# Gate products in tiles of 128 columns woven behind every chunk of a gated recurrence, with its decay weights loaded ahead

## The diff under test

Gate weights pass through two slots of 128 columns instead of one of 256, and a gate tile is issued in four pieces of two products instead of two halves of four. The recurrence yields after every chunk instead of every second, and twice instead of once after each of three earlier stages of a half. At each yield one gate piece is issued, and behind every second piece one step of the modulation. The first two blocks of decay weights of each direction are loaded ahead. ScalarE alone empties the banks of queries, values and transposed keys; the loads for the lower bounds are issued before the query products, and the arithmetic on them after. The logarithm is taken for one half of the heads at a time, and the transposes of the keys wait for the keys alone.

```diff
-def transposes(core, jobs, ident, who=None):
+def transposes(core, jobs, ident, who=None, ready=False):
...
-    products(core, len(jobs), fill, take, who or turns)
+    products(core, len(jobs), fill, take, who or turns, ready=ready)
...
-def log_decays(core, I, hT, bounds, z, k, d):
+def log_decays(core, I, hT, bounds, z, k, d, early):
...
-    for c in range(0, D, W):
+    for j, c in enumerate(range(0, D, W)):
         s = slice(c, c + W)
-        dense(core, hT, KT, SEQ, I["w_in"], (OFF_ZB if d else OFF_ZF) + c, W,
-              lambda e, tt, col, n, ps: e.activation(z[:, tt, s], ps, ACT.Sigmoid), who=lambda i: "s")
+        dense(core, hT, KT, SEQ, I["w_in"], decay_columns(d) + c, W,
+              lambda e, tt, col, n, ps: e.activation(z[:, tt, s], ps, ACT.Sigmoid), who=lambda i: "s", early=early[j:j + 1])
...
-    act.wait_ge(step.sem, step.n)
-    act.activation(z[:, :, :], z[:, :, :], ACT.Ln).then_inc(step.sem, step.one())
+    return step.n
...
             with core.scope() as sb2:
                 lower_bounds(core, I, sb2, bounds)
-                dense(core, hT, KT, SEQ, I["w_in"], OFF_Q, D,
-                      lambda e, ct, t0, n, ps: copy(core, e, qT[:, ct, t0:t0 + n], ps), transposed=True, early=early)
-            dense(core, hT, KT, SEQ, I["w_in"], OFF_I, D,
-                  lambda e, tt, col, n, ps: copy(core, e, v[:, tt, col:col + n], ps))
+                dense(core, hT, KT, SEQ, I["w_in"], OFF_I, D,
+                      lambda e, tt, col, n, ps: copy(core, e, v[:, tt, col:col + n], ps), who=by_scalar)
+            decay_weights = prefetch(core, KT, I["w_in"], decay_columns(0), D)
...
-                log_decays(core, I, hT, bounds, z, k, d)
+                keys_ready = log_decays(core, I, hT, bounds, z, k, d, decay_weights)
+                if d == 0:
+                    decay_weights = prefetch(core, KT, I["w_in"], decay_columns(1), D)
+
+                def logarithms(h0):
+                    half = z[:, :, h0 * P:(h0 + HB) * P]
+                    act.wait_ge(step.sem, keys_ready)
+                    act.activation(half, half, ACT.Ln).then_inc(step.sem, step.one())
+                    return step.n
...
+                        if h0 == 0:
+                            logs_ready = logarithms(0)
+                        pe.wait_ge(step.sem, keys_ready)
                         transposes(core, [(kt[:, hh, :], [k[:, t, hc + hh * P:hc + hh * P + P] for t in range(NT)])
-                                          for hh in range(HB)], C["ident"])
+                                          for hh in range(HB)], C["ident"], lambda i: "s", ready=True)
+                        pe.wait_ge(step.sem, logs_ready)
...
                         products(core, HB, fill, take, lambda i: "s", ready=True)
+                        if h0 == 0:
+                            logs_ready = logarithms(HB)
+                        yield True
                         yield True
...
-                            if i % 2:
-                                yield True
+                            yield True
...
+    tiles = [(j, off, ct) for j, off in enumerate((OFF_GB, OFF_ZGB, OFF_ZGA)) for ct in range(KT)]
+    slots = [w[:, :, i * P:i * P + P] for i in range(2)]
+
+    def load(n):
+        if n >= 2:
+            sp.wait_ge(summed.sem, n - 1)
+        _, off, ct = tiles[n]
+        here = landed[n % 2]
+        weight_load(slots[n % 2], I["w_in"], KT, off + ct * P, P)(sp).then_inc(here.sem, here.sixteen())
+
+    load(0)
+    load(1)
+    for n, (j, _, ct) in enumerate(tiles):
+        for k0 in range(0, KT, PIECE):
+            yield True
...
+            for k in range(k0, k0 + PIECE):
+                ins = pe.matmul(bank[:, :], slots[n % 2][:, k, :], hT[:, k, :], start=k == 0, stop=k == KT - 1)
+        ins.then_inc(summed.sem, summed.one())
+        if n + 2 < len(tiles):
+            load(n + 2)
...
+def beside_recurrence(gates, conditions):
+
+    more = [True, True]
+    while any(more):
+        for _ in range(2):
+            if more[0]:
+                more[0] = next(gates, 0)
                 yield True
+        more[1] = more[1] and next(conditions, 0)
...
                 weave(gated_recurrence(core, I, C, hT, oT, spare, query_w, query_landed, spilled),
-                      gate_products(other, I, hT, w, rows, gates), modulation(other, I, C, mod_dram))
+                      beside_recurrence(gate_products(other, I, hT, w, rows, gates), modulation(other, I, C, mod_dram)))
```

More of the change, by code:

```diff
@@ L1029, in merge_groups, with decay_columns @@
               lambda e, ct, t0, n, ps: copy(core, e, ya[:, ct, t0:t0 + n], ps), transposed=True, early=early)
-def log_decays(core, I, hT, bounds, z, k, d):
+def decay_columns(d):
+    return OFF_ZB if d else OFF_ZF
+def log_decays(core, I, hT, bounds, z, k, d, early):
     nc = core.nc
-    dve, act = nc.vector, nc.scalar
+    dve = nc.vector
     step = core.step
     W = core.ring[0].shape[2]
-    for c in range(0, D, W):
+    for j, c in enumerate(range(0, D, W)):
         s = slice(c, c + W)
-        dense(core, hT, KT, SEQ, I["w_in"], (OFF_ZB if d else OFF_ZF) + c, W,
-              lambda e, tt, col, n, ps: e.activation(z[:, tt, s], ps, ACT.Sigmoid), who=lambda i: "s")
+        dense(core, hT, KT, SEQ, I["w_in"], decay_columns(d) + c, W,
+              lambda e, tt, col, n, ps: e.activation(z[:, tt, s], ps, ACT.Sigmoid), who=lambda i: "s", early=early[j:j + 1])
         dve.wait_ge(core.emptied_s.sem, core.emptied_s.n)
@@ L1057, in lower_bounds @@
     top = sb("top", [P, 2, D])
[L1058 to L1061, removed]
+    dve.wait_ge(core.landed.sem, core.landed.n)
     dve.tensor_tensor(top[:, :, :], bounds[:, :, 0], bounds[:, :, 1], ALU.max).then_inc(step.sem, step.one())
@@ L1105, in gated_recurrence @@
             core.load(lower[:, :, :], dram(I["masks"], 0, [[P, P], [4 * P * P, 2], [1, P]]))
+            for d, src in enumerate((I["lb_fwd"], I["lb_bwd"])):
+                for j in range(2):
+                    load_rows(core, bounds[:, d, j, :], src, j * D, D)
+            by_scalar = lambda i: "s"
+            dense(core, hT, KT, SEQ, I["w_in"], OFF_Q, D,
+                  lambda e, ct, t0, n, ps: copy(core, e, qT[:, ct, t0:t0 + n], ps), transposed=True, who=by_scalar,
+                  early=early)
             with core.scope() as sb2:
                 lower_bounds(core, I, sb2, bounds)
-                dense(core, hT, KT, SEQ, I["w_in"], OFF_Q, D,
-                      lambda e, ct, t0, n, ps: copy(core, e, qT[:, ct, t0:t0 + n], ps), transposed=True, early=early)
-            dense(core, hT, KT, SEQ, I["w_in"], OFF_I, D,
-                  lambda e, tt, col, n, ps: copy(core, e, v[:, tt, col:col + n], ps))
+                dense(core, hT, KT, SEQ, I["w_in"], OFF_I, D,
+                      lambda e, tt, col, n, ps: copy(core, e, v[:, tt, col:col + n], ps), who=by_scalar)
+            decay_weights = prefetch(core, KT, I["w_in"], decay_columns(0), D)
             dve.wait_ge(spilled.sem, spilled.n)
+            act.wait_ge(step.sem, step.n)
             yield True
@@ L1249, in gate_products @@
     sp, pe, act = nc.sync, nc.tensor, nc.scalar
-    landed, copied = core.weights[1], core.emptied_s
+    landed, copied = (core.weights[1], Signal(nc, "gate_weights_landed_odd")), core.emptied_s
     summed, stored = Signal(nc, "gate_summed"), Signal(nc, "gate_stored")
-    W, DEEP = 2 * P, KT // 2
+    PIECE = 2
     bank = core.bank[1]
@@ L1257, in gate_products @@
     at = copied.n
-    chunks = [(j, off, c) for j, off in enumerate((OFF_GB, OFF_ZGB, OFF_ZGA)) for c in range(0, D, W)]
-    n = 0
-    for j, off, c in chunks:
-        if n:
[L1262 to L1265, removed]
-                yield True
[L1267 to L1280, removed]
@@ L1281, in gate_products @@
-    sp.wait_ge(stored.sem, stored.n)
+    tiles = [(j, off, ct) for j, off in enumerate((OFF_GB, OFF_ZGB, OFF_ZGA)) for ct in range(KT)]
[10 more added lines that the diff above has]
+        for k0 in range(0, KT, PIECE):
+            yield True
+            if k0 == 0:
+                pe.wait_ge(landed[n % 2].sem, 16 * (n // 2 + 1))
+                if n:
+                    pe.wait_ge(copied.sem, at + n)
+            for k in range(k0, k0 + PIECE):
[3 more added lines that the diff above has]
+            load(n + 2)
+        act.wait_ge(summed.sem, n + 1)
+        if n:
+            act.wait_ge(stored.sem, 16 * n)
+        act.copy(out[:, :], bank[:, :]).then_inc(copied.sem, copied.one())
+        sp.wait_ge(copied.sem, at + n + 1)
+        sp.dma_start(kept[j][:, ct, :], out[:, :]).then_inc(stored.sem, stored.sixteen())
@@ L1284, in first_block @@
+    sp.wait_ge(stored.sem, stored.n)
+def beside_recurrence(gates, conditions):
[4 more added lines that the diff above has]
+                more[0] = next(gates, 0)
+                yield True
+        more[1] = more[1] and next(conditions, 0)
 def first_block(core, I, C, X, x_landed, scratch, spill, gates, mod_dram):
```

## The program it belongs to

```python
z = einsum('bsd,dc->bsc', h, w_in)
qkv_a, g_a, q_b, zf_fwd, zf_bwd, i_b, g_b, zgate_a, zgate_b = split(z)

def hgrn2_scan(q, i, z_f, lb):          # once forward, once on flipped tokens
    f = lb + (1.0 - lb) * sigmoid(z_f)  # lb: cumulated softmax of lb_fwd / lb_bwd
    return gla_chunk_scan(q, 1.0 - f, i, log(f))

def gla_chunk_scan(q, k, v, log_f):     # 8 heads of 128, 16 chunks of 32 tokens
    b = cumsum(log_f in the chunk); b_last = its last row
    q_t = q * exp(b); k_t = k * exp(-b); k_s = k * exp(b_last - b)
    o_intra = tril(q_t @ k_t.T) @ v
    # chunk by chunk:
    o_inter = q_t @ state
    state = exp(b_last) * state + k_s.T @ v
    return o_intra + o_inter

o_b = rms_norm(o_fwd + o_bwd) * silu(g_b)
merged = sigmoid(zgate_a) * y_a + sigmoid(zgate_b) * (o_b @ w_proj_b)
```

## Baseline

| what | value |
|---|---|
| time, median of 3 runs (lowest to highest) | 4187.07 us (4181.71 to 4189.62) |
| profiled execution: its time, its span | 4190.27 us, 4188.5 us |
| mean granted TensorE clock of the profiled execution | 0.903 |
| TensorE matmul busy | 3467.6 us (83%) |
| VectorE, ScalarE, GpSimd busy | 1189.2, 634.1, 324.1 us |
| gate products (L1272), busy and idle before | 215.5 us, 23.0 us |
| loads of `ada_weights`: number, size, median to landing | 48, 1024 KB, 5.1 us |
| loads of `gate_weights`: number, size, median to landing | 12, 1024 KB, 6.3 us |

### Profiler output for the unedited kernel

The page is one execution under the profiler, slowest core; times in us unless marked ns, Lnnn a source line. Parts: engine busy times, 40 slices in busy tenths (PEclk is TensorE's granted clock), DMA queues, the critical chain, the costliest instruction groups (busy, mean ns, idle before and its releaser), DMA issues. The chain is left out here.

```text
span 4188.5 us, 51180 instructions
## 1 busy us (share of the span) xinstructions
PE 3467.6 (83%) x21652; PEld 2008.3 (48%) x21652; DVE 1189.2 (28%) x2276; ACT 634.1 (15%) x1178; POOL 324.1 (8%) x463
## 2 busy tenths in 40 slices
PE   7999888888978887489599999698767799777766
PEld 3766376555533453268533333356666537332222
DVE  2314402313322118864410000124344235300000
ACT  1105001001120102231110000122211013110000
POOL 0000000000000000000101111103544000010000
PEclk9999899989978998799699999798767799899999
DMA  3111222442451010010589999511100302489999
GB/s 130 61 60 33 84 81 77 143 131 92 149 215 62 27 41 24 0 31 21 188 316 396 394 395 395 176 46 26 22 12 15 119 21 68 160 323 403 403 401 359
DMA packets 263928, 638.54 MB, mean 152 GB/s; under 512 B 63876, under 2 KB 114772, under 8 KB 256406
## 3 DMA queue, kind: packets, MB, share of 16 engines
q1 hardware_dynamic: 253654, 612.20, 39.3%
q0 software_dynamic: 10048, 23.07, 2.4%
HBM read 594.18 MB, written 41.05 MB: 152 GB/s over the span
## 5 line engine op out<-in xcount | busy, mean ns | idle before, releaser
L385 PE MATMUL bank<-weights_l,hT_l 128*128 128x256 f32 (+3 forms) x1552 | 475.8, 473 | 23.8 <-DMA weights_l<-in_w_in 19.4
L385 PEld LDWEIGHTS bank<-weights_l,hT_l 128*128 128x128 f32 (+1 forms) x1552 | 334.1, 221 | 163.1 <-issue 97.1
L1779 PE MATMUL bank<-expert_weights_l,expert_tokensT_l 128*32 128x512 f32 x3072 | 338.1, 596 | 12.9 <-DMA expert_weights_l<-in_moe_w 10.9
L1984 PE MATMUL bank<-expert_weights_l,expert_tokensT_l 128*64 128x512 f32 x1024 | 239.8, 615 | 82.4 <-DMA expert_weights_l<-in_moe_w 81.3
L380 PE MATMUL bank<-hT_l,weights_l 128*128 128x512 f32 (+1 forms) x832 | 289.7, 510 | 17.3 <-DVE qT_l L316 11.9
L1272 PE MATMUL bank<-hT_l,gate_weights_r 128*128 128x512 f32 x384 | 215.5, 714 | 23.0 <-DMA gate_weights_r<-in_w_in 22.9
L380 PEld LDWEIGHTS bank<-hT_l,weights_l 128*128 128x128 f32 x832 | 160.8, 194 | 144.4 <-issue 129.5
L1779 PEld LDWEIGHTS bank<-expert_weights_l,expert_tokensT_l 128*32 128x32 f32 x3072 | 109.8, 110 | 227.6 <-issue 226.5
L1653 POOL DMA_INDIRECT expert_rows_l<-normed_rows,row_numbers_l x16 | 15.4, 960 | 2509.1 <-DMA row_numbers_l<-selected_rows 2504.8
L1984 PEld LDWEIGHTS bank<-expert_weights_l,expert_tokensT_l 128*64 128x64 f32 x1024 | 79.2, 140 | 232.5 <-issue 176.7
L1814 PE MATMUL bank<-expert_weights_l,rows 128*32 128x512 f32 x1536 | 167.9, 592 | 0.9 <-ACT rows L1854 0.9
(11 more groups left out here) (494 smaller groups left out, 4708.6 us busy)
## 6 DMA issues: line engine op xcount, KB each, us to landing
expert_weights_l<-in_moe_w SPq DMA_DIRECT2D x192, 2048.0 KB, 25.2
ada_weights_r<-in_ada_w SPq DMA_DIRECT2D x48, 1024.0 KB, 5.1
weights_l<-in_w_in SPq DMA_DIRECT2D x9, 2048.0 KB, 7.8
weights_l<-in_w_in SPq DMA_DIRECT2D x15, 1024.0 KB, 5.3
gate_weights_r<-in_w_in SPq DMA_DIRECT2D x12, 1024.0 KB, 6.3
weights_l<-in_od_w_in SPq DMA_DIRECT2D x7, 1024.0 KB, 5.5
gate<-gate_rows_r SPq DMA_DIRECT2D x24, 256.0 KB, 2.5
weights_l<-in_ev_w_in SPq DMA_DIRECT2D x3, 2048.0 KB, 10.7
```

The lines of the kernel that those rows point to most:

```text
L385: ins = pe.matmul(bank[r:r + x.shape[1], :n], x, w_sb[:, k, :n], start=k == 0, stop=k == kt - 1)
L1779: return pe.matmul(bank[q * STRIP:(q + 1) * STRIP, :], xs[:, k, e, g * STRIP:(g + 1) * STRIP], w[:, j, h * HALF:(h + 1) * HALF], start=k = ...
L1984: ins = pe.matmul(bank[h * S:h * S + S, :], rows(k), ring[r][:, k % DEEP, h * HALF:(h + 1) * HALF], start=k == 0, stop=k == KT - 1)
```

## On the chip

New time over old: 0.9823, so faster.

The changed kernel took 4114.05 us (median of four runs, 4108.57 to 4117.24) against 4188.34 us before (median of four): a ratio of 0.9823, 95% interval 0.9806 to 0.984.

The account below looks back on a forecast made before the run. TensorE was taken to bound the kernel from near 480 to near 1220 us. Waits of 69 us removed, less 9 grown, net 60, plus 12 of clock: 4187 - 72, about 4115 us, 8 times in 10 between 4075 and 4152.

Parts of the forecast that it names:

- TensorE bounds the stretch, and the saving reaches the end: From the query products near 480 us to the weave's end near 1220, TensorE bounds; later stages follow in sequence.
- Waits of 69 us are removed: TensorE's waits for query copy (11.9 us), decay weights (19.4), gate weights (some 20), state updates (12) and logarithm (some 6) go.
- The wait for modulation weights grows by 9 us: After the recurrence some 6 modulation steps instead of 3 remain, each behind a 5.1 us load; the 5.9 us wait may grow by 9.
- A fuller TensorE gives back 12 us of clock: In the stretch TensorE bounds, filled gaps win back part of the granted clock, some 12 us, estimated from two windows.
- The way to a slower kernel: Woven 480 us at clock 0.75 instead of 0.89 take 90 us longer, kernel 4215 us; chance of slower 0.03.

## Review

### Why the prediction was right

The forecast was 4115 us, 72 us less than the 4187 us measured before it; the kernel took 4114.05 us against 4188.34 us. **The main cause**: the woven stretch, in which TensorE runs recurrence, gates and modulation in one order, became 77 us shorter (742 to 665 us), 43 us by waits that went and 34 us by the same matmuls running at a granted clock of 0.96 instead of 0.90. It takes both halves of the gate change. The other changes (decay weights loaded ahead, banks emptied by ScalarE, the logarithm split) gave 28 us alone (4156.98 us). On top of them, two half slots with coarse pieces (four gate products behind every second chunk) brought the kernel to 4136.42 us, fine pieces (two products behind every chunk) with one slot to 4201.82 us, and both together to 4114.05 us.

- *TensorE bounds the stretch, and the saving reaches the end.* Right. What follows the weave took 2967.2 us after and 2966.5 before.
- *Waits of 69 us are removed.* Right, and a little low: those of TensorE for gate weights (22.9 us), decay weights (19.4), state updates (12.9) and a query copy (11.9) went altogether, and that behind the logarithm halved from 14.7 to 7.4, as the keys still wait for VectorE: 74 us.
- *The wait for modulation weights grows by 9 us.* Mis-sized: it grew by 18, from 5.9 to 23.8 us. The forecast counted only the leftover steps at the end, 14.9 us for some six of them; six waited there, 10.1 us. The other 13.7 us stand at five block ends, which it did not look at: after every eight modulation steps SyncE first stores the finished block, behind 2.84 us of VectorE additions, and the next load then takes 5.0 us. Each also slowed the gate products right behind it, by some 7 us in all. Before the change these block ends cost no wait; a weave that turns faster reached them before the load was in.
- *Left out:* new waits behind ScalarE, 4.4 us for a bank of values, 4.6 us for gate copies and 3.0 us more for the conditions. Together with the modulation and some 1 us of smaller ones, 31 us came back, so that the net of the waits is 43 us, not 60.
- *A fuller TensorE gives back 12 us of clock.* Mis-sized the other way: 34 us. The term was called an estimate from two windows, one with TensorE busy throughout at a clock of 1.00 and one idle for a tenth of the time at 0.83; no working leads from them to 12. It took the clock to follow the idle share, and idle time does not size it. All that is not the gate change (decay weights ahead, banks emptied by ScalarE, the split logarithm), alone, took away 26 us of idle and gave back 1.9 us of busy time: three waits of 9.6 to 11.9 us went, but one of 4.4 came and one grew from 2.8 to 11.2, and behind each of the five the matmuls lost 1.5 to 3.1 us, no more behind the long waits than behind the short.

  Half slots with coarse pieces had nearly the idle time of the changed kernel (56.4 against 54.2 us) and yet 25 us more busy time, at 0.92: 18 of 48 groups of four gate products were slow (4.65 us or more where 3.60 to 3.70 is usual), 16 of them behind a stop between two chunks of the recurrence in a row, twelve of these stops 0.20 us long and four 2.02. With that variant's gaps between chunks filled by modulation steps these stops were gone, no group was slow without a wait of 0.87 us or more ahead of it, and 16 of the 25 us came back while the gate products still came in fours. So a large part of the lost clock goes with the stops between two chunks in a row, short as most of them are. Whether the stop does it, or two chunks of small products side by side, is not shown: the filler took away both.
- *The way to a slower kernel, small matmuls between every pair of gate matmuls keeping the clock down, 4215 us.* The opposite happened: with the pieces spread, 89 of 96 took 1.88 to 1.99 us for four records, with the granted clock at 1.00 from 700 to 735 us, and six of the other seven (2.71 to 3.78 us) stood behind waits of 2.1 to 5.8 us. (The terms as given, 4187 - 60 + 90, make 4217; and the 90 us stretch the idle time with the rest, where the 421.1 us that TensorE was busy in those 480 would give 79.) What can make this change slower is the other half: without the second slot the wait for gate weights rose to 61.8 us, and the pieces behind it ran at the lower level (up to 3.78 us for four records).

So the total was right because a term that was 17 us too good (the waits) met one that was 22 us too poor (the clock). That they cancelled was luck; the sum by itself confirms neither.

The Trainium skill, in "TensorE: Matmul & The Clock Gate", section "A second HAM failure mode: psum-queue depth-cycling", tells of a kernel, in bf16 and with another cause, in which TensorE "micro-idles between MM groups frequently enough" that the clock swings between its two levels. Such a swing shows in this trace too: before the change gate groups of eight records took 5.38 us in some places and 3.68 in others (granted clock 0.68 and 1.00), with only 0.20 us stops since the group ahead. That filling the gaps took 16 us of busy time away fits it.

What stays open: of the 25 us of busy time between coarse and fine pieces, 16 came with filling the stops; whether the other 9 come from gate products behind every chunk, or from the different place and number of the waits that remain, no run separates. Nor does any run keep the 0.20 us stops and part the small products, or the reverse.

### What to carry to other kernels

Cutting filler work finer shortens the time from the last use of a buffer to its next need, so give it a second slot first: here the same fine pieces were worth 22 us with two slots and cost 45 us with one. Where a chain of small dependent matmuls runs, put independent matmuls into every gap, even a short one (here 24 of 28 were 0.2 us), and read the gain in TensorE's busy time as well as in its waits. And when a weave turns faster, look again at every other line in it: a load that was just in time before becomes the next wait.

### What the runs showed of the hardware that was not expected

- The granted clock did not follow the idle share: 26 us less idle in the stretch changed its mean from 0.90 to 0.91, and 25 us less busy time came at nearly equal idle (56.4 and 54.2 us) with 0.92 against 0.96.
- The cost of a wait in clock did not go by its length: in the dense products 3.1 us of slow matmuls came behind a wait of 4.45 us, and 1.5, 2.5 and 3.0 behind waits of 9.58, 9.86 and 11.91.
- The same eight gate records took 3.68 or 5.38 us where nothing had waited longer than 0.20 us since the group before; four records behind a wait of 6.56 us took 3.78 us instead of 1.96.
